# Norm tiles in the feed-forward stretches turned by DMA transposes in place of TensorE transposes

### What is the reference?

```python
h = rms_norm(x, norm1_g)                       # first norm
z = h @ w_in                                   # 10248 columns: three branches, gates
...                                            # short conv, forgetting attention (8 heads),
                                               # cross-attention into 256 memory tokens
merged = (sigmoid(ga) * (y_conv @ w_br_conv) + sigmoid(gb) * (y_fox @ w_br_fox)
          + sigmoid(gc) * (y_xa @ w_br_xa))
x = x + merged @ w_o
h2 = rms_norm(x, norm2_g)                      # second norm
gu = h2 @ w_ffn_in                             # 2 x 2816 columns
x = x + (silu(gu[..., :2816]) * gu[..., 2816:]) @ w_ffn_out
```

### What does the change do?

A tile of the second batch's first norm, and a tile of the second norm from tile 8 on, gets one step `dtr` in place of `tr` and `tre`: a DMA on the SyncE queue that reads the bf16 buffer, transposes and writes into the region `H`. Whoever waited for `tre` of such a tile waits for that DMA's semaphore; so does VectorE before it fills the buffer again. The other 36 tiles are as before.

```diff
+def turned_by_dma(i):
+    which, b, t = i
+    return which == "1" and b > 0 or which == "2" and t >= 8
 
 def norm_back(i):
-    return [("tr", i), ("tre", i)]
+    return [("dtr", i)] if turned_by_dma(i) else [("tr", i), ("tre", i)]
...
-            take(step, "xnb", next_of("xnb", (0, 1)), ("tr", k))
+            take(step, "xnb", next_of("xnb", (0, 1)), ("dtr" if turned_by_dma(k) else "tr", k))
...
+    for kind, k in steps:
+        if kind == "dtr":
+            s = place[("xn", k)]
+            dtr_count[s] += 16
+            dtr_value[k] = (s, dtr_count[s])
...
+        def transposed(i):
+            if turned_by_dma(i):
+                s, value = dtr_value[i]
+                return s_dtr[s], value
+            return at("tre", i)
...
+                elif kind == "dtr":            # SyncE's program
+                    which, b, t = k
+                    e.wait_ge(*at("xn", k))
+                    if which == "1":
+                        e.wait_ge(*at("mm", ("wo", b - 1, NT - 1, 1)))
+                    else:
+                        e.wait_ge(*at("mm", ("gate", "xa", b, 7, 3)))
+                    s, value = dtr_value[k]
+                    nc.sync.dma_start_transpose(out=norm_dst(k), in_=xnbs[place[("xn", k)]][:]).then_inc(s_dtr[s], 16)
...
-                            e.wait_ge(*at("tre", ("1", k[1], k[2])))       # matmuls of v
+                            e.wait_ge(*transposed(("1", k[1], k[2])))
...
-                            e.wait_ge(*at("tre", ("2", k[1], k[2] * 8 + k[4] * 4 + 3)))   # in-projection
+                            e.wait_ge(*transposed(("2", k[1], k[2] * 8 + k[4] * 4 + 3)))
...
-                        e.wait_ge(*at(*free))                              # VectorE, before xn
+                        e.wait_ge(*(transposed(free[1]) if free[0] == "dtr" else at(*free)))
```

More of the change, by code:

```diff
@@ L514, in build_program @@
             take(step, "u", k[2] % 2, ("tap0", k))
+    dtr_value = {}
+    dtr_count = [0] * 2
+    for kind, k in steps:
[3 more added lines that the diff above has]
+            dtr_value[k] = (s, dtr_count[s])
     xt_value, yt_value = {}, {}
@@ L543, in semaphore @@
             return es.enter_context(nc.semaphore(name))
-        sem = {kind: semaphore("s_" + kind) for kind in per_kind if kind not in ("part", "xload", "yload", "x1st", "ost")}
+        sem = {kind: semaphore("s_" + kind) for kind in per_kind if kind not in ("part", "xload", "yload", "x1st", "ost", "dtr")}
+        s_dtr = [semaphore(f"dtr{i}") for i in range(2)]
         s_w = {p: semaphore(f"dw{p[0]}{p[1]}") for ps_ in W_PLACES for p in ps_}
@@ L740, in sync_program @@
                 e.wait_ge(s_y[s], yt_count[s])
+            for s in range(2):
+                e.wait_ge(s_dtr[s], dtr_count[s])
         def pool_program(e):
@@ L841, in tensor_program @@
                         elif what in ("mk", "mv"):
-                            e.wait_ge(*at("tre", ("m", k[1], 1)))
+                            e.wait_ge(*transposed(("m", k[1], 1)))
                         elif what == "wo":
@@ L884, in tensor_program @@
                     e.wait_ge(s_wf, 16)
-                    e.wait_ge(*at("tre", ("1", b, t)))
+                    e.wait_ge(*transposed(("1", b, t)))
                     group(bank[4][:, t * 8:(t + 1) * 8],
@@ L1001, in scalar_program @@
                     e.wait_ge(*at("tr", k))
-                    if which == "1" and b:
-                        e.wait_ge(*at("mm", ("wo", b - 1, NT - 1, 1)))
-                    elif which == "2":
+                    if which == "2":
                         e.wait_ge(*at("mm", ("gate", "xa", b, 7, 3)))
```

### Where does the old version spend its time?

The page is one execution under the profiler, slowest core; times in us unless marked ns, Lnnn a source line. Parts: engine busy times, 40 slices in busy tenths (PEclk is TensorE's granted clock), DMA queues, the critical chain, the costliest instruction groups (busy, mean ns, idle before and its releaser), DMA issues.

```text
span 3038.0 us, 46636 instructions; the slowest of 8 cores (3030.0 to 3038.0 us)
## 1 busy us (share of the span) xinstructions
PE 2919.5 (96%) x16129; PEld 1436.3 (47%) x16450; DVE 1025.8 (34%) x1722; ACT 1302.5 (43%) x2214; POOL 222.5 (7%) x269
## 2 busy tenths in 40 slices
PE   6999999999999999999999999989999999999999
PEld 3555555444444444444445555554444444444444
DVE  3344444233344422122213444441333444221211
ACT  5677776233551333144215777761336414320110
POOL 1000000001000101011100000000010001101110
PEclk9999999999999999999999999999999999999999
DMA  8422110436313877796581211112452219676943
GB/s 171 70 25 26 22 22 1 49 54 82 46 28 42 182 109 117 146 168 114 117 137 15 36 15 22 22 17 34 68 79 29 49 28 208 105 118 138 119 75 106
DMA packets 271537, 228.83 MB, mean 75 GB/s; under 512 B 9258, under 2 KB 241360, under 8 KB 271312
## 3 DMA queue, kind: packets, MB, share of 16 engines
q0 software_dynamic: 236688, 136.35, 36.7%
q1 hardware_dynamic: 33696, 89.14, 9.0%
q10 hardware_dynamic: 928, 0.35, 0.1%
HBM read 328.59 MB, written 33.55 MB: 119 GB/s over the span
## 4 chain that ended last, share of the span: by engine, by line
PE 90%; DMA 4%; ACT 2%; issue 2%; DVE 1%; ACTq 0%; POOL 0%; DVEq 0%; SPq 0%; POOLq 0%
PE bank L852 72%; PE bank_tr L852 6%; PE bank L929 4%; PE bank L912 3%; PE bank L765 3%; DMA out<-xt 1%; DMA W<-w_in 1%; DMA W<-w_ffn_out 1%; PE bank L916 1%; PE bank_tr L879 1%; DMA out<-Q 1%; ACT pb L1067 1%; PE bank_tr L765 1%; DMA Q<-x 1%; PE bank L937 0%
## 5 line engine op out<-in xcount | busy, mean ns | idle before, releaser
L852 PE MATMUL bank<-R,W 128*128 128x512 bf16 x4324 | 1032.8, 380 | 21.3 <-ACT tmp L1107 5.0
L852 PEld LDWEIGHTS bank<-R,W 128*128 128x128 bf16 x4424 | 425.5, 98 | 507.9 <-issue 27.4
L1067 ACT ACTIVATE pb<-bank,bias_all,key_scale 128x512 bf16<-128x512 f32 (+3 forms) x640 | 444.7, 711 | 187.1 <-PE bank L912 103.2
L852 PE MATMUL bank<-VYC,W 128*128 128x512 bf16 (+1 forms) x1571 | 360.8, 370 | 1.7
L852 PE MATMUL bank<-R,VYC 128*128 128x512 bf16 x1443 | 327.7, 380 | 1.5
L1073 ACT ACTIVATE tmp<-bank 128x512 f32<-128x512 f32 x192 | 114.6, 597 | 461.0 <-PE bank L852 460.8
L1107 ACT ACTIVATE tmp<-bank 128x512 f32<-128x512 f32 x176 | 104.9, 597 | 457.0 <-PE bank L852 456.7
L1330 DVE TENSOR_TENSOR VYC<-bank,tmp 128x512 bf16<-128x512 f32 x176 | 121.8, 692 | 480.5 <-PE bank L852 397.9
L929 PE MATMUL bank<-VYC,pb 128*128 128x129 bf16 x2176 | 228.2, 220 | 16.4 <-ACT pb L1067 14.3
L929 PEld LDWEIGHTS bank<-VYC,pb 128*128 128x128 bf16 x2176 | 170.5, 98 | 147.7 <-issue 37.5
L852 PEld LDWEIGHTS bank<-VYC,W 128*128 128x128 bf16 x1600 | 156.5, 98 | 176.7
(11 more groups left out here) (131 smaller groups left out, 2617.5 us busy)
## 6 DMA issues: line engine op xcount, KB each, us to landing
W<-w_in POOLq DMA_DIRECT2D x62, 512.0 KB, 9.0
xt<-x SPq DMA_DIRECT2D x52, 512.0 KB, 7.0
VYC<-w_ffn_in POOLq DMA_DIRECT2D x46, 512.0 KB, 15.7
W<-w_ffn_in POOLq DMA_DIRECT2D x42, 512.0 KB, 12.0
Q<-out SPq DMA_DIRECT2D x64, 256.0 KB, 3.6
out<-Q SPq DMA_DIRECT2D x64, 256.0 KB, 3.1
W<-w_ffn_out POOLq DMA_DIRECT2D x22, 512.0 KB, 7.9
out<-xt SPq DMA_DIRECT2D x20, 512.0 KB, 8.1
```

Source lines behind the costliest of these rows:

```text
L852: m = nc.tensor.matmul(out, lhsT=l, rhs=r, start=(i == 0), stop=(i == len(pairs) - 1))
L1067: act(out=pbs[place[step]][:, c0:512], in_=bank[place[("qk", k)]][:, c0:512], func=AF.Exp, scale=key_scales(h, j // 4)[:, j % 4:j % 4 + 1] ...
```

### How long did it take before?

| what | value |
|---|---|
| time, median of 3 runs | 3042.9 us (3040.37 to 3049.28) |
| the profiled execution's own time | 3039.57 us |
| its span on the slowest core | 3038.0 us (other cores 3030.0 or more) |
| TensorE matmuls busy (PE) | 2919.5 us, 96% |
| ScalarE busy (ACT) | 1302.5 us, 43% |
| VectorE busy (DVE) | 1025.8 us, 34% |
| GpSimd's DMA queue (weights) | 136.35 MB, 36.7% of 16 engines' span |
| SyncE's and ScalarE's DMA queue | 89.14 MB, 9.0% |
| TensorE transposes in the chain of work that ended last (line 879) | 1% |

### Faster or slower?

Change in run time: -0.38%.

The kernel is faster by 0.4%: the ratio to the kernel before is 0.9962, 95% interval 0.9951 to 0.9974. On a time before of 3043.3 us that is 11.6 us less, 3031.8 us. (The plain median of all 16 runs after, 3035.6 us, includes runs in which one die had a lower clock; the ratio leaves them out.)

What follows compares the result with a forecast made beforehand. TensorE was taken to bound the kernel where the change acts: 3042.9 - 32 x 0.61 (19.5) = 3023.4 us, plus 1 to 2 us more waiting for weights, gave 3025 us, range 3016 to 3060 us.

Steps and rivals of the forecast that it cites:

- later weights: Feed-forward stretches: some weight loads land later beside the DMA transposes, adding 1 to 2 us to TensorE's waits of 6.8 us.
- TensorE's time: Between feed-forward matmuls: 32 norm tiles leave TensorE's queue at 0.61 us each, 19.5 us, all on its path.
- the DMA transposes fit beside the rest: Feed-forward stretches: 32 transposes of 256 KB on SyncE's queue fit in the DMA engines' idle 26%, 5.3 us a tile.
- few us: Unpriced by any row: one DMA transpose estimated at a few us, inside the DMA engines' idle room.
- The strongest counter-case: Feed-forward stretches: transposes exceed 5.3 us, weight loads fall behind TensorE, about 1.5 us lost per tile, near 3075 us; slower 0.21.
- ScalarE's freed time: Feed-forward stretches: removing the 1.02 us copy out of PSUM gains nothing, as ScalarE is busy only 101 of 325 us.

### Why was the prediction right in direction and too large?

The forecast was 3025 us, from 32 tiles x 0.61 us = 19.5 us off TensorE's path and 1 to 2 us lost to later weights. The ratio 0.9962 makes 3031.8 us, a gain of 11.6 us: direction and range held, but the forecast gain of 18 us was half as large again as the measured one. The main cause of the gain is that TensorE no longer makes 32 x 8 transposes, at 0.44 us for eight of them.

- **The main cause of the gain, TensorE's time, was right, and its size was the step that failed.** The prediction took the time from the first transposed weight load to the next matmul's load, 0.61 us, as what a tile costs. Its cost in the queue is 0.44 us. The distance from one norm tile to the next in the in-projection was 21.17 us with the eight transposes, 20.72 us without them, and 21.61 us with sixteen, the same to 0.01 us on all eight cores. With all 32 tiles left out, neither turned by TensorE nor by DMA, the mean of the cores fell from 3033.2 to 3018.9 us, 14.3 us = 32 x 0.45; with each of them turned twice on TensorE it rose by 10.2 us, 32 x 0.32, since some waits shrank. The missing 0.17 us were never the transposes': their first weight load starts 0.21 us ahead of its own matmul, while the matmul before still streams, and the loads behind catch up. The rows that the prediction read show it: the next eight loads take 1.45 us, where eight take 1.61 us in the steady stream. So about 5 us of the 19.5 were never there to be gained.
- **That the DMA transposes fit beside the rest was nearly right.** The prediction held that the idle share of the DMA engines leaves 5.3 us for each tile and that a transpose needs less. On average they fit: each added 2.7 us to the 16 engines' work, and with them the mean of the cores was 3019.3 and 3021.1 us in two sets of runs, against 3018.9 us with no transposes at all. So they gave back 0.4 to 2.2 us. The prediction had allowed 1 to 2 us, and that this size came out is luck: it was allowed for later weights, and TensorE's waits for weights did not grow (5.7 us on the slowest core in the first batch's feed-forward part, before 6.8); what was lost was lost behind residual loads. The "few us" from issue to landing were low: the median was 10.1 us.
- **Where they hurt was not foreseen.** At the joint of the first out-projection and the second in-projection, residual loads came late, each of them issued only when a store had landed and freed its buffer, VectorE's residual add held its PSUM bank, and TensorE waited 5.8 us and then 3.7 us on the slowest core, with a lower clock behind the first wait. From the last gated product of the first in-projection to the last of the second it took 236.2 us without transposes, 239.3 and 240.0 us with them, and 237.0 us with the four tiles of that place back on TensorE, which gives up 1.8 us of removal. With the same four issued from ScalarE's queue it took 242.4 us, so SyncE being held while it issues is not needed for the loss; stores took 5.8 us to land there, against 5.2 us without transposes. But the hold costs as well: with these four turned twice from SyncE's queue it took 250.1 us, with stores landing no later than after the change (5.5 us) and SyncE held for 18.6 us in place of 9. How the loss of the changed kernel divides between the two is not shown.
- **The strongest counter-case, late transfers everywhere and 3075 us, did not come, but at one place the room was nearly used up.** Its sum does not come out either: 1.5 us lost net over 32 tiles is 48 us and would make 3091 us; 3075 us are 1 us net for a tile. Turning only those four tiles twice brought the ratio to 1.0007. The cost there is steep, not proportional: the first turning of the tiles of this stretch cost 3 to 4 us, the second turning of four of them 10 us more.
- **ScalarE's freed time was taken as worth nothing.** No run contradicts it: in an in-projection TensorE's wait for ScalarE went from 2.5 to 2.0 us, but to 2.05 us also in the kernel that turns the tiles twice on TensorE and keeps ScalarE's copies.
- **The slowest core.** The metric is the slowest of eight cores. Leaving the 32 tiles out gave 14.3 us on the mean core and, on the slowest, a ratio of 0.9964 (0.9941 to 0.9987), about 11 us, whose interval holds the changed kernel's 0.9962. How much of the last 2 to 3 us is the spread of the cores, and how much the transposes, these runs do not settle.

The Trainium skill, "Advanced Engine Details and Errata", section "X-Bar Transpose (TRN2)", says that transpose DMAs on this chip "are as fast as regular DMAs". This case's trace disagrees for 256 KB tiles from SBUF to SBUF amid other traffic, and the measurement decides: in the first batch's feed-forward part they took 10.7 us in the median to landing, against 3.9 us for a 256 KB store and 5.9 us for a 256 KB load on the same queue, and over the whole run 2.4 us of the 16 engines in their own packets against 0.80 us.

### What carries over to other kernels?

Price an operation in a full TensorE queue by the distance between two repeats of the loop with and without it, or by doubling it; the span of its own weight loads holds part of its neighbour's time. A DMA that replaces TensorE work is cheap where the DMA engines have room for it, so ask it stretch by stretch: at the joint where residual loads, stores and weight prefetch already meet, a few tiles are better left on TensorE (that stretch was 2 to 3 us shorter so; for the kernel as a whole it is likely and not settled, a ratio of 0.9935 against 0.9962 with overlapping intervals). Ask the same of the queue that issues it: whatever stands behind the transpose there waits for its issue. And a gain read on one core shows on the slowest of eight only as far as the cores' waits stay alike; compare the mean of the cores too.

### What did the runs show that was not expected?

- A DMA transpose holds the queue that issues it: 1.2 to 10.7 us on SyncE, where a plain transfer takes 0.33 to 1.9 us. Issued from ScalarE's queue, four of them held it for 1.2 to 2.4 us each.
- 256 KB turned by DMA took 3.0 to 19.2 us to land, 1,056 packets and 2.4 us of all 16 engines; a plain transfer of that size took 0.80 us of them.
- Four transposes more, 1 MB in all, cost 10 us in one stretch of 240 us, while the other 28 were nearly free: with four tiles on TensorE and 28 turned by DMA the mean of the cores was 3017.4 us, against 3018.9 us with none turned at all.
- After a wait of 5.8 us TensorE's granted clock was 0.61 over the next 4.6 us, its weight loads 0.43 us apart in place of 0.22; a long wait costs more than its own length.
